# Loading the FFN input weights as units of 256 gate and 256 up columns

### Which function is being tuned?

```python
D_MODEL = 1024
D_FF = -(-8 * D_MODEL // (3 * 256)) * 256      # 2816
...
h = modulate(rms_norm(x, norm_ffn_w[layer]), sh2, sc2)
f_gate, f_up = jnp.split(h @ w_ffn_in[layer], 2, axis=-1)
ffn = (jax.nn.silu(f_gate) * f_up) @ w_ffn_out[layer]
x = x + gt2[:, None, :] * ffn
```

### What does the change do?

A ring slot now holds 256 gate columns (its first half) and the matching 256 up columns (its second half), fetched by two DMAs. There are 11 such units in place of 6 groups; a unit frees one slot. The FFN output weights are loaded after units 1, 3, 5, 7, 9 and 10.

```diff
-        def wfi_group(col0, ncol):
-            src = wfi_d.rearrange("(c p) n -> p c n", p=128)[:, :, col0:col0 + ncol]
-            return lambda slot: [(slot[:, 0:8 * ncol].rearrange("p (c n) -> p c n", c=8), src)]
+        def wfi_unit(u_):
+            v = wfi_d.rearrange("(c p) n -> p c n", p=128)
+            return lambda slot: [(slot[:, 0:2048].rearrange("p (c n) -> p c n", c=8), v[:, :, u_ * 256:(u_ + 1) * 256]),
+                                 (slot[:, 2048:4096].rearrange("p (c n) -> p c n", c=8), v[:, :, D_FF + u_ * 256:D_FF + (u_ + 1) * 256])]
...
-            for jg in range(6):
-                ncol_ = 512 if jg < 5 else 256
-                specs.append(wfi_group(jg * 512, ncol_))
-                specs.append(wfi_group(D_FF + jg * 512, ncol_))
+            for u_ in range(11):
+                specs.append(wfi_unit(u_))
...
-            for jg in range(6):
-                nfb = 4 if jg < 5 else 2
-                ncw = 512 if jg < 5 else 256
-                wgs, wgr = wnext()
-                wus, wur = wnext()
-                wgv = wgs[:, 0:8 * ncw].rearrange("p (c n) -> p c n", c=8)
-                wuv = wus[:, 0:8 * ncw].rearrange("p (c n) -> p c n", c=8)
-                for fb in range(nfb):
-                    j = jg * 4 + fb
+            wfo_at = {1: 0, 3: 1, 5: 2, 7: 3, 9: 4, 10: 5}
+            for u_ in range(11):
+                wsl_, wr_ = wnext()
+                wgv = wsl_[:, 0:2048].rearrange("p (c n) -> p c n", c=8)
+                wuv = wsl_[:, 2048:4096].rearrange("p (c n) -> p c n", c=8)
+                for fb in range(2):
+                    j = u_ * 2 + fb
...
-                wrel(2)
-                wfo_load(jg)
+                wrel(1)
+                if u_ in wfo_at:
+                    wfo_load(wfo_at[u_])
```

More of the change, by code:

```diff
@@ L1043, in body @@
                             P.op("pe", L("matmul", banks[bkg][:, :], lhsT=wgv[:, cch, fb * 128:(fb + 1) * 128], rhs=hT[:, cch, s * 512:(s + 1) * 512],
-                                         start=(cch == 0), stop=(cch == 7)), reads=[wgr] + (RHa if cch < 4 else RHb)[4 * s:4 * s + 4], writes=[RB[bkg]])
+                                         start=(cch == 0), stop=(cch == 7)), reads=[wr_] + (RHa if cch < 4 else RHb)[4 * s:4 * s + 4], writes=[RB[bkg]])
                         bku = nbank()
@@ L1047, in body @@
                             P.op("pe", L("matmul", banks[bku][:, :], lhsT=wuv[:, cch, fb * 128:(fb + 1) * 128], rhs=hT[:, cch, s * 512:(s + 1) * 512],
-                                         start=(cch == 0), stop=(cch == 7)), reads=[wur] + (RHa if cch < 4 else RHb)[4 * s:4 * s + 4], writes=[RB[bku]])
+                                         start=(cch == 0), stop=(cch == 7)), reads=[wr_] + (RHa if cch < 4 else RHb)[4 * s:4 * s + 4], writes=[RB[bku]])
                         par = s % 2
```

### What does the profiler show before the change?

One profiled execution on the slowest core, in us unless ns is written; L12 is line 12 of the kernel. 1 busy time (PEld: TensorE's weight loads), 2 busy tenths in 40 slices (PEclk: granted clock), 3 DMA queues, 4 the chain that ended last, 5 costly groups with the idle time before them and its releaser, 6 DMA issues.

```text
span 1613.6 us, 23141 instructions; the slowest of 8 cores (1596.9 to 1613.6 us)
## 1 busy us (share of the span) xinstructions
PE 1192.3 (74%) x8045; PEld 668.3 (41%) x8045; DVE 566.6 (35%) x1241; ACT 577.5 (36%) x1336; POOL 187.2 (12%) x265
## 2 busy tenths in 40 slices
PE   0288868686766777778697887787676577778997
PEld 0143446574542333333343344565554233333443
DVE  0222034646642811111254202355654281111143
ACT  0443325554543621111145323466555362111111
POOL 4001002023130000000000100033122000000000
PEclk9999989787977988899898998998998798889999
DMA  9713211113113245554422231100000023555311
GB/s 210 121 27 53 39 20 23 27 28 53 27 27 52 30 57 85 83 95 69 92 105 79 39 67 27 27 1 1 2 1 1 1 29 56 87 95 86 53 40 65
DMA packets 62692, 84.01 MB, mean 52 GB/s; under 512 B 2930, under 2 KB 48370, under 8 KB 62578
## 3 DMA queue, kind: packets, MB, share of 16 engines
q0 software_dynamic: 56816, 63.98, 26.0%
q1 hardware_dynamic: 5762, 18.55, 3.3%
HBM read 138.12 MB, written 8.39 MB: 91 GB/s over the span
## 4 chain that ended last, share of the span: by engine, by line
PE 65%; DMA 10%; ACT 9%; DVE 8%; issue 6%; SPq 1%; POOL 0%; DVEq 0%; ACTq 0%; POOLq 0%
PE bk L186 65%; DMA wr<-w_ffn_in 6%; DVE region L186 4%; ACT region L186 3%; DMA gt_bc<-brow 2%; ACT hT L186 2%; SPq L186 1%; DVE arena L186 1%; DVE tmpf L186 1%; ACT junk L186 1%; DMA region<-w_ffn_out 1%; DVE hT L186 1%; ACT xnb L186 1%; ACT tmpf L186 1%; ACT arena L186 0%
## 5 line engine op out<-in xcount | busy, mean ns | idle before, releaser
L186 PE MATMUL bk<-hT,wr 128*128 128x512 bf16 x2048 | 472.7, 393 | 76.0 <-DMA wr<-w_ffn_in 76.0
L186 PEld LDWEIGHTS bk<-hT,wr 128*128 128x128 bf16 x2048 | 205.3, 101 | 335.2 <-issue 115.0
L186 PE MATMUL bk<-region,arena 128*128 128x512 bf16 (+1 forms) x1280 | 194.3, 311 | 31.6 <-DMA region<-w_ffn_out 12.5
L186 PE MATMUL bk<-arena,region 128*128 128x512 bf16 x624 | 167.5, 404 | 28.9 <-DVE arena L186 25.0
L186 PE MATMUL bk<-region 128*128 128x128 bf16 x1280 | 153.7, 237 | 44.9 <-DVE region L186 32.6
L186 DVE TENSOR_TENSOR arena<-bk,tmpb 128x512 bf16<-128x512 f32 x88 | 60.9, 692 | 335.6 <-PE bk L186 334.4
L186 ACT ACTIVATE tmpb<-bk 128x512 bf16<-128x512 f32 x88 | 52.5, 597 | 338.6 <-PE bk L186 338.5
L186 PEld LDWEIGHTS bk<-region,arena 128*128 128x128 bf16 x1280 | 103.9, 99 | 124.7 <-issue 41.9
L186 PEld LDWEIGHTS bk<-region 128*128 128x128 bf16 x1280 | 119.1, 107 | 62.9 <-issue 54.6
L186 DVE CAST region<-bk 128x512 bf16<-128x512 f32 x112 | 76.6, 689 | 98.1 <-PE bk L186 98.0
L186 PE MATMUL bk<-wr,hT 128*128 128x512 bf16 x384 | 93.6, 398 | 18.9 <-ACT hT L186 17.5
(11 more groups left out here) (135 smaller groups left out, 1204.4 us busy)
## 6 DMA issues: line engine op xcount, KB each, us to landing
wr<-w_ffn_in POOLq DMA_DIRECT2D x20, 1024.0 KB, 11.6
wr<-w_in POOLq DMA_DIRECT2D x12, 1024.0 KB, 12.5
region<-w_ffn_out POOLq DMA_DIRECT2D x10, 1024.0 KB, 18.7
X<-x SPq DMA_DIRECT2D x16, 512.0 KB, 3.7
wr<-w_ada POOLq DMA_DIRECT2D x8, 1024.0 KB, 9.0
y<-X SPq DMA_DIRECT2D x16, 512.0 KB, 2.6
region<-w_ada POOLq DMA_DIRECT2D x2, 2048.0 KB, 39.4
wr<-w_out POOLq DMA_DIRECT2D x4, 1024.0 KB, 9.0
```

The costliest lines, as they stand in the source:

```text
L186: return lambda e: getattr(e, name)(*a, **k)
```

### How long did it take before?

| | |
|---|---|
| median of 3 runs | 1616.54 us (1615.14 to 1616.78) |
| profiled execution, its own time | 1615.19 us |
| span of its slowest core (core 2) | 1613.6 us |
| TensorE matmul busy | 1192.3 us (74% of the span) |
| GpSimd's DMA queue: packets, MB, share of 16 engines | 56816, 63.98, 26.0% |
| mean granted TensorE clock, all cores | 0.895 to 0.902 |
| loads of 1 MB of FFN input weights: count, issue to landing | 20, 11.6 us |
| FFN input of the second block | begins at about 1330 us of the span |

### Did it help?

Run time went down by 5.7%.

The kernel with the change takes 1525.29 us (median of 9 runs, 1521.87 to 1591.97), the kernel before 1617.2 us (median of 10 runs): a ratio of 0.9433, 95% interval 0.9422 to 0.9444. Medians and extremes here are over all runs; the ratios leave out disturbed ones, in which the cores of a die ran at a lower clock.

What follows compares the result with a forecast made beforehand. TensorE's waits for FFN input weights by DMA bound the stage; removing them gains 97 us, less 3 us for last output weights and 4 us for late units, leaving about 90 us: 1526 us, range 1510 to 1556.

Steps and rivals of the forecast that it cites:

- 10.4 us for each full group: FFN input matmuls: a full group's 37.9 us period falls to 27.5 us of matmuls, gaining 10.4 us, some of it clock.
- 46 us a block: Gain per block on the FFN input: four full groups at 10.4 us plus about 4 us of the shorter last pause.
- 97 us in all: Gain on FFN input matmuls before deductions: two blocks of 46 us and 5 us for the first block's longer idle.
- the 10.97 us from a load's issue to its landing: FFN input before the change: TensorE's pause for weights put at 10.97 us, returning in every group.
- 20.9 us of DMA time for each 27.5 us: FFN input: a group moves 3 MB in 20.9 us of DMA time and now has 27.5 us, so DMA keeps up.
- narrow rows to be no dearer: Weight loads with 256-column rows: packets half as long, yet bytes cost no more; a half-size load already landed in 5.75 us.
- strongest way to a slower kernel: Small packets cost by count: two units and output weights take 40 us of DMA, about 1632 us; slower's chance 0.03.
- the first block's 12.5 us wait for the output weights: End of first block: the 12.5 us wait stays, as the next block's input weights remain queued ahead of the output weights.
- 4 us for late units: FFN input: 4 us taken off the gain for weight units that land late.
- 3 us for a wait at the end of the second block: End of second block: TensorE may wait some 3 us for the last FFN output weights, taken off the gain.

### Why was the prediction right?

**The main cause: before, only half of the next group could be loaded while a group was used; now a whole unit can.** A group needed a gate slot and an up slot of a ring of three, so the load of the up half was issued only when the last matmuls on the gate slot before it were done, and TensorE waited in each of the 10 groups that follow a first one. The change removed 76.0 us of such idle time on the core that set the end before, and 19.1 us of slower matmuls behind the pauses; on the mean of the eight cores it was 62.1 us and 23.4 us. Three runs settle it. With narrow loads but separate slots for gate and up the kernel took 1656.05 us, so narrowness is not the cause. With the old wide loads and a fourth slot it took 1529.12 us, so whole groups ahead suffice. With two slots, hence only 1 MB ahead as in the kernel before, but a whole unit, it took 1525.9 us, the same as the change's 1525.29.

**The size of the gain.** The forecast took the period of a full group before, 37.9 us, less 27.5 us of unbroken matmuls: 10.4 us for each full group, 46 us a block and 97 us in all, from the waits of core 2, the slowest before. It called the 10.97 us from a load's issue to its landing the pause. TensorE worked through the first part of that time and idled 8.30 us; the matmuls behind were slower (start us, us, what, in brackets the idle time before):

```profile
1409.69 29.63 PE L186 MATMUL bk<-hT,wr 128*128 128x512 bf16 x128 [8.30 <-DMA wr<-w_ffn_in]
```

The sum is right all the same, since 8.30 + 29.63 = 37.93 us is the period that it used. That core's own spans agree: 1613.6 us before, 1514.0 us after, 99.6 us less. Its ring matmuls account for 76.0 us of idle and 472.7 - 453.6 = 19.1 us of matmul time, and its wait for output weights fell by 12.5 - 8.8 = 3.7 us; together 98.8. The period of a full group, two units now, was put at 27.5 us; on core 5 the loads of every second unit start 27.64 us apart (612.06 and 639.70).

**The DMA keeps up.** The forecast took 20.9 us of DMA time for each 27.5 us and held narrow rows to be no dearer. The share in the stage is 0.81, or 22.4 us of 27.6, and no load came late. Whether narrow rows cost more is not settled. Over the eight cores, the DMA engines' time for GpSimd's queue (its share times the span) is 423 to 454 us in the wide kernel with a fourth slot, mean 438, and 441 to 474 us in the changed one, mean 453, for 77616 packets in place of 56816. But with the same 56816 packets the kernel before took only 404 to 420 us, mean 410, so the time also moves without a change of packets. The forecast's strongest way to a slower kernel was a price by packet count that takes two units and their output weights from 20.9 to 40 us of DMA time; 22.4 us refutes it.

**The remaining wait.** The forecast kept the first block's 12.5 us wait for the output weights, with the next block's input weights queued ahead. It stayed, at 8.8 us on core 2 and 10.7 us on core 5. With only the order of the last two shares of output weights turned round, the wait went, and the ratio to the kernel before fell from 0.9433 to 0.9343.

**Two terms that failed, and one that was missing.** The forecast took off 4 us for late units and 3 us for a wait at the end of the second block. Neither came: there is no idle time before the ring's matmuls, and in the second block the last three shares of output weights are issued together, some 40 us ahead of the last unit's end (1288.13 + 154.8 = 1443), because no next block's load waits in front of them (start us, us, what):

```profile
1403.19 2.22 POOL L186 DMA_DIRECT2D region<-w_ffn_out  x3
```

The forecast had tied those loads to the units' ends, but only a load that waits ahead of them in the queue ties them. Missing was the step from one core to the others. Core 2 had the longest waits before the ring's matmuls, 76.0 us, where the other cores had 54.2 to 67.9 us. Core 2 gained 99.6 us, but the mean of the eight cores gained 1604.9 - 1519.0 = 85.8 us (idle and slower matmuls on the ring, 62.1 + 23.4 = 85.5), and core 5, the last to end in the profiled execution after, 1609.9 - 1526.2 = 83.7 us. On core 5 the group that holds the convolution matmuls, which the diff does not touch, also takes 173.1 us after 168.1, at a mean clock over the span of 0.913 (core 2: 0.918). Which core ends last changes from run to run: after the change it was core 5 in one, core 1, 3, 4 or 7 in others. Why some cores get a lower clock there stays open. The 7 us taken off for waits that never came happened to cover most of it, so that 1526 us came so close to 1525.29 is in part luck.

### What carries over to other kernels?

Count what a ring holds ahead in the consumer's whole working sets: with three slots and a working set of two, half a set is ahead and every set pauses; with a set in one slot, one set ahead was enough here. Look at what stands in front of a load in its issue queue: a load that waits for a slot holds back loads behind it that wait for nothing, and moving a release in the program changes only that order. And price the gain on each core, not only on the slowest one: here the slowest had the longest waits, and another core set the end afterwards.

### What was not expected of the hardware?

The same idle time cost much more in many short pauses than in fewer long ones, because each pause made the matmuls behind it slower, and a longer pause not more so. On the slowest cores, the kernel before idled 76.0 us in 10 pauses of 3.1 to 9.3 us before the ring's matmuls, and the kernel with narrow loads in separate slots 76.9 us in 20 pauses of 3.3 to 5.6 us; the matmuls themselves took 472.7 and 504.7 us, against 453.2 without pauses. That is 19.5 / 10 = 2.0 and 51.5 / 20 = 2.6 us of slower matmuls for each pause, on top of its length; over all cores of the kernel before it is 1.9 to 2.7 us. The windows show the clock behind it. In the kernel with 20 pauses, two stretches of 3 us behind a pause of 3.68 us (us, then the busy time of TensorE's matmuls and weight loads, VectorE, ScalarE and GpSimd; granted clock, DMA share and GB/s last):

```profile
1373.00:1376.00 3.00, 2.96 (x8) 1.04 (x9) 0.00 (x0) 0.00 (x0) 0.00 (x0) 0.50 0.67 90
1376.00:1379.00 3.00, 3.00 (x15) 1.35 (x14) 0.69 (x1) 0.60 (x1) 0.00 (x0) 1.00 0.00 0
```

Right behind the pause the granted clock was 0.50, the 1.2 GHz level, and 8 matmuls took as long as 15 in the next stretch at 1.00. Behind a pause of 8.30 us in the kernel before, the first 8 matmuls took 3.3 us, at 0.50 too. Over longer stretches: first the kernel with 20 pauses, over ten of them in its first block, then the changed kernel, over the FFN input of its second block:

```profile
582.00:774.00 192.00, 151.60 (x591) 62.22 (x590) 25.59 (x37) 22.14 (x38) 21.22 (x25) 0.84 0.55 76
```

```profile
1288.00:1443.00 155.00, 154.87 (x716) 70.48 (x717) 32.89 (x52) 29.51 (x50) 18.53 (x22) 0.99 0.68 98
```

A mean of 0.84 lies between the two levels of 2.4 GHz and 1.2 GHz, in a stretch with a pause in every unit; 0.99 is nearly all of it at the upper one. The Trainium skill ("TensorE: Matmul & The Clock Gate", section "What's actually happening") tells of a gate that halves the clock after idling; these windows agree.
